# Moving GpSimd's gate products behind the next edge addition in the second half of a ConvFFN

**Trace summary.** The page is one execution under the profiler, slowest core; times in us unless marked ns, Lnnn a source line. Parts: engine busy times, 40 slices in busy tenths (PEclk is TensorE's granted clock), DMA queues, the critical chain, the costliest instruction groups (busy, mean ns, idle before and its releaser), DMA issues.

```text
span 960.1 us, 14730 instructions; the slowest of 8 cores (954.2 to 960.1 us)
## 1 busy us (share of the span) xinstructions
PE 863.3 (90%) x4448; PEld 400.2 (42%) x4448; DVE 545.3 (57%) x737; ACT 462.4 (48%) x674; POOL 182.4 (19%) x218
## 2 busy tenths in 40 slices
PE   0579779788988997999899999999999999999998
PEld 0334334343443443444344444444444444444443
DVE  4577545753563434234357888884266877778322
ACT  2253556586767776788624454543113444334000
POOL 3001032114104530000003233230002232331000
PEclk9999979999999999999999999999999999999999
DMA  8997463273202202955549878661785334331232
GB/s 169 184 199 173 80 118 78 47 142 55 37 21 60 74 33 60 226 141 156 170 109 209 149 120 132 109 115 44 201 214 133 68 72 81 66 67 23 88 131 88
DMA packets 54651, 106.63 MB, mean 111 GB/s; under 512 B 28592, under 2 KB 29872, under 8 KB 54192
## 3 DMA queue, kind: packets, MB, share of 16 engines
q0 software_dynamic: 13968, 47.73, 29.9%
q1 hardware_dynamic: 40608, 57.96, 21.1%
HBM read 129.29 MB, written 16.78 MB: 152 GB/s over the span
## 4 chain that ended last, share of the span: by engine, by line
PE 70%; DVE 8%; issue 8%; DMA 6%; ACT 5%; POOL 1%; ACTq 0%; DVEq 0%; SPq 0%; POOLq 0%
PE ps L698 23%; PE ps L577 19%; PE ps L715 16%; PE ps L664 5%; PE ps L681 4%; DMA arena<-w_ada 4%; DVE arena L1064 3%; DMA arena<-x 2%; DVE arena L1067 2%; ACT arena L808 2%; ACT arena L742 1%; DVE arena L962 1%; PE ps L668 1%; ACT arena L820 1%; DVE arena L911 0%
## 5 line engine op out<-in xcount | busy, mean ns | idle before, releaser
L698 PE MATMUL ps<-arena 128*128 128x512 bf16 x1408 | 307.3, 380 | 5.2 <-DVE arena L911 2.8
L577 PE MATMUL ps<-arena 128*128 128x512 bf16 x1016 | 260.4, 390 | 23.7 <-DVE arena L962 16.3
L698 PEld LDWEIGHTS ps<-arena 128*128 128x128 bf16 x1408 | 137.8, 98 | 173.2 <-issue 9.7
L808 ACT ACTIVATE arena<-ps 128x1024 bf16<-128x1024 f32 (+2 forms) x160 | 140.0, 894 | 51.0 <-PE ps L668 26.9
L577 PEld LDWEIGHTS ps<-arena 128*128 128x128 bf16 x1016 | 96.7, 100 | 141.9 <-issue 45.5
L715 PE MATMUL ps<-arena 128*128 128x512 bf16 x704 | 152.3, 379 | 0.8 <-DVE arena L1067 0.8
L1064 DVE SCALAR_TENSOR_TENSOR arena<-ps,arena 128x1023 f32<-128x1023 f32 x88 | 112.5, 1279 | 65.0 <-POOL arena L1178 32.5
L1067 DVE SCALAR_TENSOR_TENSOR arena<-ps,arena 128x1022 f32<-128x1022 f32 x88 | 112.7, 1281 | 9.5 <-DVE arena L1064 0.5
L837 ACT ACTIVATE arena<-ps,arena 128x1024 f32<-128x1024 f32 x88 | 96.1, 1107 | 39.7 <-PE ps L698 39.6
L715 PEld LDWEIGHTS ps<-arena 128*128 128x128 bf16 x704 | 68.8, 98 | 84.2 <-issue 1.3
L664 PE MATMUL ps<-arena 128*128 128x512 bf16 (+1 forms) x320 | 90.5, 354 | 8.7 <-ACT arena L808 8.4
(11 more groups left out here) (93 smaller groups left out, 650.6 us busy)
## 6 DMA issues: line engine op xcount, KB each, us to landing
arena<-w_up POOLq DMA_DIRECT2D x44, 512.0 KB, 6.6
arena<-x SPq DMA_DIRECT2D x32, 512.0 KB, 5.3
arena<-w_ada POOLq DMA_DIRECT2D x24, 512.0 KB, 7.8
arena<-x1d SPq DMA_DIRECT2D x24, 512.0 KB, 5.4
x1d<-arena SPq DMA_DIRECT2D x16, 512.0 KB, 2.9
out<-arena SPq DMA_DIRECT2D x16, 512.0 KB, 3.2
arena<-w_down POOLq DMA_DIRECT2D x22, 256.0 KB, 7.9
arena<-w_out SPq DMA_DIRECT2D x8, 512.0 KB, 3.7
```

What stands on the lines that cost most here:

```text
L577: ins = pe.matmul(bank(BANK[u]), lhs, rhs, start=kc == 0, stop=kc == 7)
L698: ins = pe.matmul(P[:, t2 * 512:(t2 + 1) * 512], UPAN[idx % 3][:, kc, gv * 128:(gv + 1) * 128], H2T[:, kc, hf * 1024 + t2 * 512:hf * 1024 ...
L808: act.activation(out=PT[i % 3][:, 0:width], in_=bank(BANK["s", i], 2)[:, 0:width], func=AF.Exp).then_inc(s["a_p"], 1)
```

**Timings so far.**

| what | value |
|---|---|
| time before, median of 3 runs | 963.23 us (962.13 to 963.81) |
| span of the profiled execution, slowest core (core 3) | 960.1 us; all cores 954.2 to 960.1 us |
| TensorE matmul (PE) busy | 863.3 us, 90% of the span |
| VectorE (DVE) / ScalarE (ACT) / GpSimd (POOL) busy | 545.3 / 462.4 / 182.4 us |
| VectorE tap passes, L1064 and L1067 | 88 each, mean 1279 and 1281 ns |
| idle time of VectorE before L1064, put down to GpSimd's L1178 | 32.5 us |
| GpSimd gate product, L1203 | 20, mean 2352 ns |
| GpSimd idle before L1203, put down to VectorE's L1067 | 77.0 us |
| chain of work that ended last | PE 70%, DVE 8%, issue 8%, DMA 6%, ACT 5%, POOL 1% |

**Computes.**

```python
def causal_dwconv(u, w):
    s = u.shape[1]
    up = jnp.pad(u, ((0, 0), (CONV_K - 1, 0), (0, 0)))
    y = w[0] * up[:, 0:s]
    for k in range(1, CONV_K):
        y = y + w[k] * up[:, k:k + s]
    return y
...
    h2 = rmsnorm(x, norm2_g) * (1 + sc2) + sh2
    u = causal_dwconv(h2 @ w_up, ffn_conv_w)
    u_gate, u_val = jnp.split(u, 2, axis=-1)
    y = (jax.nn.silu(u_gate) * u_val) @ w_down
    return x + g2 * y
```

**Change tried.** In the second half, the planned time of a gate product that GpSimd computes goes from 3.95 to 4.9 us after the planned end of its up product. The next up product's edge addition is planned 3.43 + 1.2 = 4.63 us after that same end. So in GpSimd's list this gate product now stands behind that one edge addition. The first half, the other engines' lists and all waits are as they were.

```diff
@@ -273,7 +273,8 @@
             put(now + 1.3, ("st",) + key)
             if u[1] % 2:
                 put(now + 0.6, ("si", u[1] // 2))
-                put(now + 3.95, ("gt", u[1] // 2))
+                on_pool = u[1] >= 2 * NJ and u[1] // 2 % 2 == 1 and u[1] // 2 < 2 * NJ - 1
+                put(now + (4.9 if on_pool else 3.95), ("gt", u[1] // 2))
         elif u[0] in ("yb", "y"):
             put(now + 0.1, ("ye",) + key)
     return [u for _, _, u in sorted(timed)]
```

**Predicted.** TensorE bounds the second half's up products until about 800 us, then VectorE, idled by GpSimd's order; regaining 19 matmuls x 0.214 = 4.1 us, taken as 963.2 - 4.0 = 959.2 us, range 957.7 to 961.4.

**After the run.** The kernel needs nearly the same time, 0.49% less.

| | before | after |
|---|---|---|
| median time of all six executions each | 963.06 us | 958.36 us |
| ratio, 95% interval | | 0.9951 (0.9939 to 0.9964) |
| span of the profiled execution, slowest core | 960.1 us (core 3) | 958.1 us (core 0) |
| first up product to first down product of the second half | 156.07 us | 151.95 us |
| down products, up to TensorE's last matmul | 76.13 us | 76.14 us |

The kernel became faster: 0.49% by the ratio, which is 4.7 us, and 3.5 to 5.9 us by its interval.

What follows compares the result with a forecast made beforehand.

Steps and rivals of the forecast that it cites:

- What bounds the stretch: Second half's up products: TensorE sets the pace until about 800 us, then waits for VectorE to free PSUM banks.
- The gain: Second half's up products: TensorE regains 7 and 12 lost matmuls, 19 x 0.214 = 4.1 us; 4.0 us taken off the time.
- The second sum: Same gain counted per group of four up products: 14.61 - 13.7 = 0.9 us, four to five times.
- That the gain reaches the end: Down products behind the up products are unchanged and full, so the time falls from 963.2 to 959.2 us.
- That VectorE keeps up: Per four up products, VectorE's own work of 11.5 us fits into TensorE's 13.7 us, so TensorE should lose nothing.
- The way to a slower time: Late gate product holds up ScalarE's scaling pass, 0.3 us in eleven groups, giving 966 us; chance of slower 0.03.

**Why the prediction was right.**

The main cause is this. GpSimd works through its list in order. With the 2.35 us gate product (128x1024) in front of the tiny edge addition (128x2) that VectorE needs before it can work on the next up product, VectorE idled 2.81 us once in every four up products and needed 14.61 us for them, against TensorE's 13.81. The lag filled the spare PSUM banks, into which TensorE writes its up products, and from the 29th of 44 up products on TensorE waited, 4.12 us in all. With the edge addition in front TensorE waits no more: the stretch from the first up product to the first down product of the second half fell from 156.07 to 151.95 us on the cores profiled as the slowest, and by 4.1 to 4.2 us on every core. It fell to the same 151.95 us when the order was left alone and GpSimd computed only half of each product, in 1.27 us, so it is the time for which the product blocks the edge addition that costs.

- **What bounds the stretch.** The prediction saw TensorE as the bound until about 800 us and VectorE behind the lost matmuls from there on. That held: TensorE ran 448 matmuls in one piece to about 820 us, then stopped five times for banks that VectorE had not freed.
- **The gain.** The prediction took 4.0 us (19 lost matmuls at 0.214 us gave 4.1). The stretch gave 4.12 us. The second sum, 0.9 us in each of four to five groups, had the size a little high: a group of four up products lost 14.61 - 13.81 = 0.80 us, and TensorE stopped five times. The timed difference is 4.7 us with an interval of 3.5 to 5.9 us, so the rest is within what the timing can tell.
- **That the gain reaches the end.** It did: the down products behind the stretch took 76.13 us before and 76.14 us after.
- **That VectorE keeps up.** It does, but two sizes behind this step were off. The prediction set VectorE's own work of 11.5 us against 13.7 us of TensorE. TensorE takes 13.81 us for four up products, since a matmul with its gap is 0.216 us and not 0.214. And a VectorE that is catching up took 12.67 us for four, not 11.5: 0.69 us of it was still a wait for an edge addition behind the product. The room is 1.14 us in a group, half of the 2.2 us that the prediction implied. It was enough.
- **What the prediction left out.** It told the gain as one wait after another and did not ask how many of the ten moved products matter. Because lag adds up and is worked off, moving only the fifth and sixth product brought 3.85 of the 4.12 us (stretch 152.22 us), while moving only the first two brought 1.6 us (154.51 us). The ten products together made 10 x 0.80 = 8.0 us of lag, and only about half of it reached TensorE; by this estimate the spare banks took up the other 3.9 us.
- **The way to a slower time.** The fear was that a gate product bound to the next scaling pass frees its accumulators late and holds up ScalarE. Once VectorE kept up, the product started 0.70 us after its own last input instead of 0.21 us, and on no core is a wait of ScalarE in the stretch put down to GpSimd; 41 to 43 of its 44 scaling passes waited for TensorE. (Its price was added up a little short: 0.3 us in eleven groups on 963.2 us is 966.5 and not 966 us, and the moved products are ten.)

**What to carry to other kernels.**

On an engine that takes its work in order, a short piece that another engine waits for belongs in front of a long one that nobody needs soon; look for a long idle time of the busier engine whose releaser is a very short instruction. Compare the periods of the two engines in that stretch, with the wait counted in: it was not VectorE's busy share (75% to 81% in the windows of 40 us before) that made it the bound, but 14.61 against 13.81 us. Where buffers lie between the two, the wait that costs and the place where TensorE stops can be far apart (on core 3 the first 2.81 us wait ended at 744.4 us, and TensorE first stopped ahead of 820.6 us), and breaking the lag in the middle may be worth nearly as much as removing every wait (here moving the fifth and sixth of ten products gave 3.85 of 4.12 us).

**What was not expected of the hardware.**

The edge addition takes about 0.20 us, but 0.97 us where it meets VectorE's gate product, as in this piece of the timeline of core 0 after:

```profile
847.27 1.23 DVE L1082 TENSOR_TENSOR arena<-arena 128x1024 bf16<-128x1024 f32 x1 [0.17 <-DVE arena L1068]
847.58 0.97 POOL L1179 TENSOR_TENSOR arena<-arena 128x2 f32<-128x2 f32 x1 [3.25 <-ACT arena L838]
848.66 1.28 DVE L1065 SCALAR_TENSOR_TENSOR arena<-ps,arena 128x1023 f32<-128x1023 f32 x1 [0.16 <-POOL arena L1179]
```

It began 0.31 us into VectorE's product and ended at 848.55, 0.05 us after it (848.50). This was so each time on the five cores read, one from each trace: an edge addition that began 0.02 to 1.02 us into such a product took 0.26 to 1.26 us, always until 0.04 to 0.06 us after the product's end, and one that began 0.05 to 0.13 us ahead of it took its usual 0.19 or 0.20 us. The product itself took 1.22 or 1.23 us in either case. GpSimd's own gate product shows nothing of the kind beside a tap pass, which reads PSUM and one SBUF tile: 2.36 us, against 2.35 us where VectorE stood still. The Trainium skill, "SBUF — State Buffer", section "Who interferes with whom", says that a VectorE instruction with two SBUF inputs contends with a GpSimd instruction that reads SBUF, and that one with a single SBUF input, outside the two-port modes, does not. The trace agrees with both, with 0.97 against 0.20 us for the first and 2.36 against 2.35 us for the second. It costs little here, since VectorE is busy with its product meanwhile and waits only 0.16 us.
